# Maxima of the next attention unit ahead of normalising the present one, and mLSTM gate logits in two column groups

## The diff under test

VectorE takes the maxima of the first unit ahead of the loop, and in the loop those of unit u+1 before it normalises unit u. TensorE's and ScalarE's programs in attention are unchanged. The gate logits of both kinds (input and forget) go into one PSUM bank, at partitions 0 to 7 and 32 to 39, with the two kinds taking turns within each slice of the contraction, where each kind had a bank of its own and ran through all slices before the other.

```diff
         def tensor_gates(pe, L):
-            for kind in range(2):
-                for k in range(KT):
-                    last = pe.matmul(ps[6 + kind][0:8, :], gw[:, L, k, kind, :, :].rearrange("p d h -> p (d h)"),
+
+            for k in range(KT):
+                for kind in range(2):
+                    last = pe.matmul(ps[6][32 * kind:32 * kind + 8, :],
+                                     gw[:, L, k, kind, :, :].rearrange("p d h -> p (d h)"),
                                      hT[:, k, :], start=(k == 0), stop=(k == KT - 1))
             last.then_inc(sig("gates_projected"), 1)
             yield
...
             dve.tensor_scalar(gt[LI], ps[6][0:8, :], gb[:, L, 0:1], None, ALU.add)
-            dve.tensor_scalar(gt[LF], ps[7][0:8, :], gb[:, L, 1:2], None, ALU.add)
+            dve.tensor_scalar(gt[LF], ps[6][32:40, :], gb[:, L, 1:2], None, ALU.add)
...
+            maxima(0)
             for u in range(len(units)):
-                maxima(u)
+                if u + 1 < len(units):
+                    maxima(u + 1)
                 normalise(u)
```

## The program it belongs to

```python
# differential attention: 4 heads, two 64-wide halves c each
s = jnp.einsum('bqhcd,bkhcd->bhcqk', qb, k).astype(jnp.float32) * scale
p = jax.nn.softmax(s, axis=-1)
pd = p[:, :, 0] - lam * p[:, :, 1]
o = jnp.einsum('bhqk,bkhe->bqhe', pd.astype(v.dtype), v)

# grouped-query attention: 8 query heads on 2 key heads
s = jnp.einsum('bqgrd,bkgd->bgrqk', qb, k).astype(jnp.float32) * scale
p = jax.nn.softmax(s, axis=-1)
o = jnp.einsum('bgrqk,bkgd->bqgrd', p.astype(v.dtype), v)

# mLSTM gates: 16 columns of the input projection, two directions x (input, forget) x 4 heads
gates = g.reshape(b, t, 2, 2, MLSTM_HEADS).astype(jnp.float32) + gate_b
log_i = gates[:, :, direction, 0]
log_f = jax.nn.log_sigmoid(gates[:, :, direction, 1])
```

## Where the time went without the edit

| | |
|---|---|
| median of 3 runs | 3084.79 us (3081.18 to 3092.89) |
| profiled execution, its own time | 3083.03 us |
| span in the profile | 3080.9 us |
| TensorE (PE) busy | 2588.3 us, 84% |
| VectorE (DVE) busy | 686.8 us, 22% |
| ScalarE (ACT) busy | 591.4 us, 19% |

### One profiled run, no edit

How to read it: one execution, slowest core, us unless ns; L and a number is a source line. 1 busy time by engine, 2 the same in 40 slices (tenths; PEclk the granted TensorE clock), 3 DMA queues, 4 the chain that set the end, 5 groups by cost and what they waited for, 6 DMA issues and landing times. The chain is left out here.

```text
span 3080.9 us, 33294 instructions
## 1 busy us (share of the span) xinstructions
PE 2588.3 (84%) x12271; PEld 1517.1 (49%) x12272; DVE 686.8 (22%) x1560; ACT 591.4 (19%) x1222; POOL 222.8 (7%) x369
## 2 busy tenths in 40 slices
PE   7988879788999994777898959777889984877775
PEld 3553446445444443444454536645558873444443
DVE  1233341542110114200000032432332114000002
ACT  3232200453000002111111122320252010111111
POOL 5000000000000000111111200000000001111111
PEclk9989999799999996899999979998899996999997
DMA  8101102012555432799989432110213462999991
GB/s 257 55 28 48 41 1 71 11 41 82 193 216 185 164 137 109 299 419 420 406 351 393 191 120 72 49 55 28 55 42 101 146 257 113 420 419 414 411 414 51
DMA packets 186391, 561.02 MB, mean 182 GB/s; under 512 B 24058, under 2 KB 129080, under 8 KB 133824
## 3 DMA queue, kind: packets, MB, share of 16 engines
q1 hardware_dynamic: 170816, 536.04, 45.1%
q0 software_dynamic: 14656, 20.68, 2.0%
q10 hardware_dynamic: 832, 3.15, 0.3%
HBM read 562.40 MB, written 22.02 MB: 190 GB/s over the span
## 5 line engine op out<-in xcount | busy, mean ns | idle before, releaser
L1819 PE MATMUL banks<-arena,Y 128*64 128x256 f32 x4352 | 498.2, 385 | 106.7 <-DMA arena<-in_moe_w_gate_dram 56.7
L1819 PEld LDWEIGHTS banks<-arena,Y 128*64 128x64 f32 x4352 | 327.4, 138 | 300.2 <-issue 107.6
L560 PE MATMUL banks<-hT,arena 128*128 128x512 f32 (+1 forms) x1216 | 446.0, 523 | 27.1 <-ACTq L358 12.9
L560 PEld LDWEIGHTS banks<-hT,arena 128*128 128x128 f32 x1216 | 232.9, 194 | 226.6 <-issue 198.2
L1423 PE MATMUL banks<-hT,arena 128*128 128x512 f32 (+1 forms) x1024 | 337.0, 487 | 0.4 <-ACTq L358 0.4
L1423 PEld LDWEIGHTS banks<-hT,arena 128*128 128x128 f32 x1024 | 193.2, 190 | 140.8 <-issue 127.7
L1834 PE MATMUL banks<-arena,scr 128*64 128x512 f32 x1088 | 255.2, 611 | 7.2 <-ACT scr L1853 6.4
L1423 PE MATMUL banks<-Y,arena 128*128 128x512 f32 (+1 forms) x512 | 170.3, 486 | 0.0
L1864 DVE TENSOR_TENSOR scr<-scr,banks 128x256 f32<-128x256 f32 x68 | 28.6, 421 | 543.3 <-PE banks L1819 543.3
L1834 PEld LDWEIGHTS banks<-arena,scr 128*64 128x64 f32 x1088 | 79.9, 139 | 135.6 <-issue 117.3
L1423 PEld LDWEIGHTS banks<-Y,arena 128*128 128x128 f32 x512 | 97.3, 190 | 67.9 <-issue 61.2
(11 more groups left out here) (343 smaller groups left out, 2492.4 us busy)
## 6 DMA issues: line engine op xcount, KB each, us to landing
arena<-in_moe_w_gate_dram SPq DMA_DIRECT2D x59, 2048.0 KB, 15.1
arena<-in_moe_w_up_dram SPq DMA_DIRECT2D x59, 2048.0 KB, 15.2
arena<-in_moe_w_down_dram SPq DMA_DIRECT2D x59, 2048.0 KB, 15.1
arena<-in_w_in_dram SPq DMA_DIRECT2D x76, 1024.0 KB, 5.0
arena<-in_w_ada_dram SPq DMA_DIRECT2D x48, 1024.0 KB, 6.3
arena<-in_w_branch_dram SPq DMA_DIRECT2D x32, 512.0 KB, 3.4
arena<-in_w_out_dram SPq DMA_DIRECT2D x8, 1024.0 KB, 5.2
arena<-moe_outputs POOLq DMA_DIRECT2D x6, 1024.0 KB, 7.0
```

Of the source, the lines that this page charges most:

```text
L560: last = pe.matmul(bank[:, t["t0"]:], w, hT[:, k, t["t0"]:], start=(k == 0), stop=(k == KT - 1))
L1819: last = pe.matmul(ps[2 + j][BLK * q:BLK * q + BLK, 0:256], x, third(h, j)[:, 512 * k + 256 * q:512 * k + 256 * q + 256], start=(k == 0), ...
```

## Expected

The prediction took one chain in attention, through VectorE, ScalarE and then TensorE, to set the pace. About +42 us over 48 units and -14 us from the gates gave net +28 us: 3112 us, range 3095 to 3135.

## On the chip

Run time stayed within half a per cent, up by 0.46%.

The changed kernel takes 3099.86 us (median of 14 runs, 3092.43 to 3110.69), the kernel before 3085.56 us in the same sessions (14 runs, 3074.26 to 3096.3). The ratio is 1.0046, with a 95% interval of 1.003 to 1.0062. So it is slower by about 14 us, a change clear of the noise; the ratio is just within half a per cent, and its interval reaches beyond that on one side. The profiled spans are 3098.8 and 3080.9 us.

The account below looks back on a forecast made before the run.

Parts of the forecast that it names:

- The loop: Attention, per full-width differential unit: 1.53 us wait for exponentials leaves; hand-over, transposes, scores and VectorE, together 1.95 us, enter.
- Both terms: Attention at the full clock: about +0.4 us per full-width differential unit and +0.9 per full-width grouped unit.
- The clock: TensorE in attention: new pace feels the lower clock, about +1.8 us per unit there, and is at it more often.
- The rival view: Attention, from a follow-up forecast: lower granted clock makes the loss; with scores ahead, time within 10 us of 3100; no chance given.
- The gates: Gate logits: two column groups side by side halve 13.90 us, -6.9 us per layer, -14 us in all.
- The strongest counter-case: Attention: scores ready ahead, VectorE's 1.5 us idle goes in 48 units; with gates some 80 us less, about 3005 us.

## Afterwards

### Why the prediction was right on the way and too high on the size

**The main cause of the measured +14 us (ratio 1.0046) is that the maxima were moved ahead on VectorE while TensorE still issued the scores they need behind the transposes of the unit before.** That put TensorE's transposes and scores into the loop that sets attention's pace, in the place of ScalarE's exponentials: VectorE's idle time ahead of the maxima went from 5.6 to 102.3 us over all units, while that ahead of normalising fell from 67.2 to 2.8. The attention stages grew from 212.4 to 242.2 us, and the gate logits in two column groups gave back 13.7. With the scores issued ahead of the transposes as well, the same kernel took 3016.0 us (ratio 0.9763) and attention 159.3 us; with the scores ahead and VectorE in its old order attention took 212.2 us, as before. Either order alone gains nothing, and VectorE's alone costs: with only the maxima moved and the gate logits as before, the kernel took 3117.3 us (ratio 1.009).

**The loop was predicted rightly.** The prediction said that the wait for the exponentials (1.53 us) would leave the loop and transposes and scores enter it, for +0.4 us per full-width unit (512 keys) of differential and +0.9 of grouped attention at the full clock. Measured in the pitch, the time from one unit to the next, were +0.27 (4.60 to 4.87) and +0.71 (4.10 to 4.81). Both terms were a little high, because a part of the hand-overs was counted in addition to times between starts that held it already: from the scores' start to the maxima's it is 1.18 us, where 1.13 and 0.1 were summed, and VectorE's part from the maxima to the reciprocal takes 1.44 us where the old pitch had some 1.53 with the drain and the hand-over to ScalarE behind it.

**The clock was predicted in kind, and in size for full-width units only.** The prediction held that the old pace did not feel TensorE's clock and that the new one would, with TensorE at the lower level more often. The first half holds: in differential attention of layer 1, where the lower level shows in scores of 2.08 us, the kernel before kept its 4.60 us, while the changed one has pitches of 6.28 us there, +1.7 where +1.8 was forecast. The second half holds in layer 0 only, where the granted clock fell from 0.72 to 0.67 and from 0.92 to 0.77; in layer 1 it stayed (0.76 to 0.77, 0.91 to 0.92), and what changed there is that the stretches at the lower level, mostly early in a stage, now cost time. The half-width units (256 keys) of the grouped stage in layer 0 were forecast at +0.4 us each and took +1.25. The window and the timeline of the changed kernel there, at the lower of the two levels, 1.2 GHz, granted 0.50 in this stretch from 679 to 688 us:

```profile
679.00:688.00 9.00, 6.42 (x32) 3.89 (x32) 3.93 (x14) 3.52 (x13) 0.00 (x0) 0.50 0.00 0
```

```profile
680.78 1.11 PE L1010 MATMUL banks<-consts,arena 128*128 128x128 f32 x4 [1.86 <-DVE arena L1097]
...
681.82 1.23 PE L999 MATMUL banks<-arena 64*128 64x256 f32 x4
...
683.09 0.75 DVE L1079 TENSOR_REDUCE small<-banks 128x1 f32<-128x256 f32 x2 [2.37 <-PE banks L999]
...
684.91 1.11 PE L1010 MATMUL banks<-consts,arena 128*128 128x128 f32 x4 [0.81 <-DVE arena L1097]
```

The matmuls take longer, VectorE waits 2.37 us in each unit, and the pitch is 4.13 us where it was 2.88. With matmuls added in TensorE's waits, so that the clock stayed at 0.96 to 1.00, the half-width pitch was mostly 3.16, attention took 221.1 us in place of 242.2, and the kernel 3079.6 us in place of 3099.9. So at least 21 of the 30 us that attention lost came with the lower clock (at least, because the added matmuls themselves delayed the ends of the stages), and they were lost because TensorE's work had come into the loop. The rival view, that the clock is the cause by itself, falls: with the added matmuls, at nearly the full clock, VectorE still waited 76.8 us for the scores. The kernel before had 0.72 in its first attention stage and kept its 4.60 us, and the kernel with the scores ahead and VectorE in its old order had 0.72 there too, at the same pitch. The Trainium skill, "TensorE: Matmul & The Clock Gate", section "HAM oscillation — how this bites in real kernels", describes an array that goes back to half rate again and again where each burst of matmuls is shorter than the wait for a transfer behind it. The trace agrees in part: bursts with a wait in every unit, and 0.50 granted in the stretch above. But the last wait shown, 0.81 us, is for VectorE and shorter than the 3.3 us of matmuls ahead of it, and the clock stayed low throughout the stretch.

**The term that was missed is the end of each stage.** The prediction multiplied the change of pace by all 48 units and came to +42 us. The pitches up to the last one of each stage, 40 of them, sum to +42.5 us. That this agrees is luck, as two misses cancel: the change per pitch was larger than forecast (1.06 us for 0.88 on average), and there were fewer pitches than units. Full-width units gave 25.1 us over 26 pitches where 34 were forecast for 32 units, and half-width ones 17.4 over 14 where 8 were forecast for 16, because they ran largely at the lower clock (the grouped ones +10.2 alone, forecast 3). But the last unit of a stage has nothing to take the maxima of, and its exponentials are already done: it is normalised 1.63 us (grouped 1.73) behind the one before, or 2.23 in one stage, where that took 4.60 (4.10). That gives back 10.1 us over four stages, and the first units and the tails another 2.6. These, about 13 us, are nearly the whole distance between the predicted 3112 us and the measured 3099.9, which lies in the range of 3095 to 3135. They also moved the outcome from slower by over half a per cent, which had a chance of 0.70, to just within it (0.24), though the interval of the ratio, 1.003 to 1.0062, leaves open on which side it lies.

**The gates were predicted rightly.** Two groups of columns side by side were to halve 13.90 us per layer, 14 us in all. They take 7.04 us, and the stage became shorter by 6.85 us in each layer. Whether the second column group does this without the turns within a slice was not tried. With the gates alone the kernel took 3079.9 us, ratio 0.9968 (0.9949 to 0.9988). The Trainium skill, "TensorE: Matmul & The Clock Gate", section "Why this matters for your kernels", has a row on small-M matmuls: outputs at different multiples of 32 partitions, each in its own group of columns, with 2.38x for three of them. The trace agrees for two: 13.90 / 7.04 = 1.97x.

**The strongest counter-case, scores that are ready ahead, did not happen in this change**, but it is close to what the order of both engines together gives. It was priced at 80 us below the kernel before. Measured were 71 us (3087.2 to 3016.0).

### What to carry to other kernels

When work is moved ahead on one engine, look up in the other engines' programs where its input is issued. Here TensorE issued the scores behind a wait on the present unit, and the move was worse than worthless, as it closed a longer loop (4.87 us for 4.60 at the full clock). Move the producer ahead in the same step; here the two orders together, with the gates, gained 71 us, and each alone gained nothing or lost. Count a pipeline's last turn apart from its body, and ask of every engine that comes newly into the loop whether its own clock will hold under the waits it is given.

### What the runs showed of the hardware

Adding work to TensorE made the kernel faster. In the first differential stage TensorE's recorded busy time rose from 52.6 to 62.6 us through matmuls that nobody reads, the granted clock from 0.67 to 1.00, and the stage shrank from 78.2 to 68.3 us. The same stage took 46.0 us at 0.93 with the scores issued ahead of the transposes and nothing added, so this filling is a measurement and no remedy.

The granted clock was the same 0.72 in the first differential stage of the kernel before and of the one with the scores ahead and VectorE in its old order, and it cost neither anything in pace, because no work of TensorE stood in the loop.
